# Full attention's blocks: the order of a half-slot's parts, of VectorE's preparations and of ScalarE's evictions

**Profiler page.** The page is one execution under the profiler, slowest core; times in us unless marked ns, Lnnn a source line. Parts: engine busy times, 40 slices in busy tenths (PEclk is TensorE's granted clock), DMA queues, the critical chain, the costliest instruction groups (busy, mean ns, idle before and its releaser), DMA issues. The chain is left out here.

```text
span 3157.5 us, 40143 instructions
## 1 busy us (share of the span) xinstructions
PE 2771.3 (88%) x15402; PEld 2258.1 (72%) x15402; DVE 1610.4 (51%) x1859; ACT 1121.3 (36%) x1862; POOL 1379.2 (44%) x1226
## 2 busy tenths in 40 slices
PE   6989988888889978899889999888888899798996
PEld 4868776666767768777667778677676777687784
DVE  5147536556477352375241665366654863334643
ACT  3024425555345313331111343255552542144211
POOL 4354243322378741165353633533224885303651
PEclk8999999899999989999999999999899999899998
DMA  5252233121344435653233422422113544457432
GB/s 182 81 140 94 81 107 96 61 80 60 105 156 167 143 117 156 199 194 120 76 129 105 129 94 68 129 81 80 61 54 120 184 163 134 137 144 242 138 114 74
DMA packets 393830, 378.41 MB, mean 120 GB/s; under 512 B 90528, under 2 KB 332832, under 8 KB 393632
## 3 DMA queue, kind: packets, MB, share of 16 engines
q1 hardware_dynamic: 356384, 293.97, 31.0%
q10 hardware_dynamic: 37248, 81.80, 7.0%
HBM read 247.70 MB, written 127.99 MB: 119 GB/s over the span
## 5 line engine op out<-in xcount | busy, mean ns | idle before, releaser
L263 PE MATMUL pair<-h_hi,w_hi 128*128 128x512 f32 x1792 | 751.7, 419 | 124.1 <-ACT ev L278 49.9
L243 POOL TENSOR_TENSOR w_hi<-w_stage,masks 128x256 fp32r<-128x256 f32 x432 | 404.8, 967 | 854.6 <-PE pair L263 703.3
L263 PE MATMUL pair<-h_lo,w_hi 128*128 128x512 f32 x1792 | 718.1, 401 | 0.0
L263 PE MATMUL pair<-h_hi,w_lo 128*128 128x512 f32 x1792 | 716.4, 400 | 0.0
L263 PEld LDWEIGHTS pair<-h_hi,w_hi 128*128 128x128 f32 x1792 | 350.6, 196 | 248.8 <-issue 119.2
L263 PEld LDWEIGHTS pair<-h_hi,w_lo 128*128 128x128 f32 x1792 | 348.2, 194 | 78.1
L263 PEld LDWEIGHTS pair<-h_lo,w_hi 128*128 128x128 f32 x1792 | 350.4, 196 | 70.8 <-issue 4.1
L248 POOL TENSOR_TENSOR w_lo<-w_stage,w_hi 128x256 fp32r<-128x256 f32 x432 | 356.3, 856 | 8.5
L278 ACT ACTIVATE ev<-pair 128x512 f32<-128x512 f32 x224 | 132.8, 594 | 530.6 <-PE pair L263 529.9
L214 PE MATMUL pair<-h_hi,w_hi 128*128 128x512 f32 x576 | 182.0, 397 | 42.4 <-DVE h_lo L590 26.3
L1377 ACT ACTIVATE diff_p<-pair,diff_stat 128x1024 f32<-128x1024 f32 x128 | 142.9, 1116 | 197.8 <-DVE diff_stat L1473 193.8
(11 more groups left out here) (281 smaller groups left out, 5061.8 us busy)
## 6 DMA issues: line engine op xcount, KB each, us to landing
w_stage<-in_w_in SPq DMA_DIRECT2D x132, 512.0 KB, 4.2
proj<-ev ACTq DMA_DIRECT2D x132, 512.0 KB, 2.7
gate<-proj SPq DMA_DIRECT2D x48, 512.0 KB, 3.6
prep_x<-proj SPq DMA_DIRECT2D x24, 512.0 KB, 3.5
resid<-xT SPq DMA_DIRECT2D x16, 512.0 KB, 8.3
diff_vx<-proj SPq DMA_DIRECT2D x16, 512.0 KB, 3.3
prep_g<-gc_rows SPq DMA_DIRECT2D x16, 512.0 KB, 5.6
qd_t<-prep_eg SPq DMA_DIRECT2D x16, 512.0 KB, 2.6
```

The source lines that it names most:

```text
L243: last = nc.gpsimd.tensor_tensor(w_hi[s][:, part], w_stage[s][:, part], bcast(ones, PIECE), ALU.mult)
L263: last = nc.tensor.matmul(bank(self.banks[half]), a[s][:, c, :], b[:, c, w], start=(c == 0 and n == 0), stop=(c == KC - 1 and n == 2))
```

**Timings so far.**

| what | value |
|---|---|
| time, median of 3 runs | 3156.85 us (3156.65 to 3158.28) |
| the profiled execution's own time | 3159.4 us |
| its span | 3157.5 us |
| TensorE busy, VectorE, ScalarE, GpSimd | 88%, 51%, 36%, 44% of the span |
| mean granted TensorE clock, whole span | 0.942 |
| full attention's exponentials, both layers | 128 of 1116 ns, from 478.7 us to 2357.8 us of the span |
| first layer, 640 to 720 us | TensorE busy 65.63 us, VectorE 46.23, ScalarE 43.43, GpSimd 25.04; granted clock 0.89 |
| `diff_a_lo<-pair,diff_a_hi` (the low part) on VectorE | 1222 ns each, 64 |

**Reference program.**

```python
def diff_attention(q, k, v, lam, sub_g, lam_init, cos, sin):
    ...
    q = apply_rope(q, cos, sin)
    k = apply_rope(k, cos, sin)
    qb = q.reshape(bsz, nb, B_QBLOCK, B_HEADS, 2, B_QK_DIM).transpose(1, 0, 2, 3, 4, 5)
    scale = B_QK_DIM ** -0.5

    def block(qi):
        s = jnp.einsum('bqhcd,bkhcd->bhcqk', qi, k).astype(jnp.float32) * scale
        p = jax.nn.softmax(s, axis=-1)
        a = p[:, :, 0] - lam * p[:, :, 1]
        return jnp.einsum('bhqk,bkhe->bqhe', a.astype(v.dtype), v)

    o = lax.map(block, qb)
    o = o.transpose(1, 0, 2, 3, 4).reshape(bsz, seq, B_HEADS, B_V_DIM)
    o = rmsnorm(o, sub_g) * (1.0 - lam_init)
    return o.reshape(bsz, seq, B_WIDTH)
```

**Change tried.** Three engines get another order; the operations stay the same. TensorE runs the second part of a half-slot ahead of the transposes at m=2 and 4 (after them at m=0 and 6, as before), and the sum of squares ahead of the parts at m=4. ScalarE turns the values' high part and the logarithm out between the two exponentials, loads the logarithm's table ahead of the first, and copies the rotated inputs at m=3 and 6. VectorE does the rotation in single pieces at m=1, 3, 5, 6, behind the maxima, and moves the values' low part ahead of the second reciprocal. The hunk that only cuts `rotate` in two on VectorE and some context are left out.

```diff
                         scores(n)
+                        if m == 4 and h:
+                            sum_squares(h - 1)
                         side_part(n, 0)
                         if m == 2:
                             turn_values(h)
-                        if m == 4 and h:
-                            sum_squares(h - 1)
+                        if m in (2, 4):
+                            side_part(n, 1)
                         if n:
                             turn(n - 1)
-                        if n % 2 == 0:
+                        if m in (0, 6):
                             side_part(n, 1)
-                        elif n >= 3:
+                        elif n % 2 and n >= 3:
                             sum_values((n - 3) // 2)
...
-                    def to_root(h):
-                        ready_root()
+                    def log_root(h):
                         act.wait_ge(q["total"], START + h + 1)
-                        root(act, R[:], flat(pairs[2]), P, q["log"], h + 1, q["root"])
+                        nc.scalar.activation(R[:], flat(pairs[2]), ACT.Ln, bias=eps, scale=1.0 / P).then_inc(q["log"], 1)
+
+                    def exp_root(h):
+                        act.wait_ge(q["log"], START + h + 1)
+                        nc.scalar.activation(R[:], R[:], ACT.Exp, scale=-0.5).then_inc(q["root"], 1)
...
+                        if m == 4 and h:
+                            ready_root()
                         for c in range(2):
...
-                            if c == 0 and n % 4 == 2:
+                            if c == 0 and m in (2, 6):
                                 side_out(part_of[n, 0][0])
+                            if c == 0 and m == 2:
+                                high_values(h)
+                            if c == 0 and m == 4 and h:
+                                log_root(h - 1)
                         act.wait_ge(q["recip0"], START + n + 1)
...
-                        if m == 2:
-                            high_values(h)
                         if m == 4 and h:
-                            to_root(h - 1)
-                        if n % 4 == 3:
+                            exp_root(h - 1)
+                        if m in (3, 7):
                             side_out(part_of[n, 0][0])
...
-                        if m in (4, 6) and h + 1 < HEADS:
-                            high(h + 1, m // 2 - 2)
+                        if m in (3, 6) and h + 1 < HEADS:
+                            high(h + 1, m // 3 - 1)
...
+                        more = h + 1 < HEADS
+                        if m == 0 and h:
+                            gate_up(h - 1)
+                        if m in (1, 5) and more:
+                            cosine(h + 1, m // 4)
+                        if m in (3, 6) and more:
+                            rotate(h + 1, m // 3 - 1)
+                        if m in (4, 7) and more:
+                            low(h + 1, m // 3 - 1)
                         dve.wait_ge(q["exped"], START + 2 * n + 1)
                         nc.vector.reciprocal(st[:, 3, 0:1], st[:, 2, 0:1]).then_inc(q["recip0"], 1)
-                        if m == 0 and h:
-                            gate_up(h - 1)
-                        if m in (5, 7) and h + 1 < HEADS:
-                            low(h + 1, m // 2 - 2)
-                        if m == 6 and h:
+                        if m == 5 and h:
                             norm(h - 1)
-                        dve.wait_ge(q["exped"], START + 2 * n + 2)
-                        nc.vector.reciprocal(st[:, 3, 1:2], st[:, 2, 1:2]).then_inc(q["recip1"], 1)
-                        dve.wait_ge(q["recip1"], START + n + 1)
-                        nc.vector.tensor_scalar(st[:, 4, 0:1], st[:, 3, 1:2], nlam, None, ALU.mult).then_inc(q["nlam"], 1)
                         if m == 2:
                             ...
+                        dve.wait_ge(q["exped"], START + 2 * n + 2)
+                        nc.vector.reciprocal(st[:, 3, 1:2], st[:, 2, 1:2]).then_inc(q["recip1"], 1)
+                        dve.wait_ge(q["recip1"], START + n + 1)
+                        nc.vector.tensor_scalar(st[:, 4, 0:1], st[:, 3, 1:2], nlam, None, ALU.mult).then_inc(q["nlam"], 1)
...
-                        if m in (3, 5) and h + 1 < HEADS:
-                            rotate(h + 1, m // 2 - 1)
```

More of the change, by code:

```diff
@@ L1398, in _ @@
                                 .then_inc(q["a_hi"], 1)
-                        if n % 4 == 0:
+                        if m in (0, 4):
                             side_out(part_of[n, 0][0])
-                        if m in (4, 6) and h + 1 < HEADS:
-                            high(h + 1, m // 2 - 2)
+                        if m in (3, 6) and h + 1 < HEADS:
+                            high(h + 1, m // 3 - 1)
                         if m == 7:
@@ L1411, in _ @@
                     side_out(tail_half(2))
-                    to_root(HEADS - 1)
+                    ready_root()
+                    log_root(HEADS - 1)
+                    exp_root(HEADS - 1)
                     side_out(tail_half(3))
@@ L1418, in _, with cosine @@
                 def _(dve):
-                    def rotate(h, n, XR=XR):
+                    def cosine(h, n):
                         dve.wait_ge(q[f"x_in{n}"], START + 80 * (h + 1))
@@ L1423, in rotate @@
                         nc.vector.tensor_tensor(x[:], x[:], cos[:], ALU.mult).then_inc(q["cosined"], 1)
+                    def rotate(h, n, XR=XR):
+                        x = X[n][h % 2]
                         dve.wait_ge(q["cosined"], START + 2 * h + n + 1)
@@ L1450, in _ @@
                     for n in range(2):
+                        cosine(0, n)
                         rotate(0, n, XR0[n])
```

**Effect.** Change in run time: -3.3%.

| what | before | after |
|---|---|---|
| time, median (lowest to highest) | 3156.82 us (3156.65 to 3158.28) | 3054.94 us (3046.99 to 3057.38) |
| ratio after / before, 95% interval | | 0.9666 (0.9651 to 0.9680) |
| the profiled execution's own time | 3159.4 us | 3046.99 us |
| its span | 3157.5 us | 3045.1 us |
| first to last exponential, first layer | 478.7 to 808.1 us | 477.8 to 753.5 us |

The kernel is faster by 102 us by the medians and by 105 us by the ratio (0.0334 x 3156.8). The two stages of full attention grew shorter by 53.7 and 52.9 us, 106.6 together.

What follows compares the result with a forecast made beforehand. TensorE was taken to bound full attention. Per layer 29 us of waits plus 17 us of clock, less 6 us taken back, over two layers gave 80 us: 3157 - 80 = 3077 us, range 3052 to 3107.

Steps and rivals of the forecast that it cites:

- What bounds the stage: Full attention, about 320 us per layer: TensorE sets the pace, busy in 65.6 of 80 us of a middle stretch.
- The waits for the values' low part `v_lo` (before the transposes of step m=2) and for the logarithm (before those of m=4): Before the transposes, per layer: four waits fall from 5.5 to 1.3 us, three from 5.3 to 1.2 us.
- The clock: TensorE matmuls behind each of seven long waits per layer run slow: 2.5 us lost each time, 17 us per layer.
- The other VectorE moves are off TensorE's path: VectorE moves other than that of `v_lo`, in full attention: claimed off TensorE's path, with no gain counted for them.
- I take back 6 us per layer for new short waits: Full attention: deduction of 6 us per layer because the VectorE and ScalarE loop runs near TensorE's 8.6 us a step.
- the 29 us of the sum: TensorE's waits at m=2 and m=4, saved per layer: 4 x (5.5 - 1.3) + 3 x (5.3 - 1.2).
- the 92 us of the sum: Full attention, both layers: waits and clock gained, 46 us per layer, before the 6 us per layer taken back.
- The way to slower that was named: Single bank and fuller exponential gap make TensorE wait over 1.6 us in each of 64 steps: 3170 us, chance 0.03.

**Why the prediction was off by 22 us, and where it was right.**

The cause of the gain is that TensorE's idle time in full attention went from 48 to about 11 us per layer, and with it the slow stretches behind it: its busy time for the same matmuls went from 283.0 to 266.0 us in the first layer. Putting matmuls whose result nobody reads into the waits, nothing else moved, gained 27 us, so the slow stretches are a cost of their own. The two stages gave 106.6 us together. The parts, each alone in the kernel before: TensorE's order 60 us, ScalarE's 40 us, VectorE's 33 us; TensorE's and ScalarE's together 82 us; all three 102 us. They are worth less together than the sum of 134, since they shorten the same waits.

- **What bounds the stage: right.** TensorE was said to set the pace and its waits to name the loss. Each order taken alone gained where it shortened TensorE's waits, and after the whole change TensorE is busy in 266 of the stage's 277 us, VectorE in 203 and ScalarE in 183.
- **The waits for the values' low part `v_lo` (before the transposes of step m=2) and for the logarithm (before those of m=4): right, and so are the remainders.** They were to shrink from some 5.4 us to 1.3 us for the bank's eviction and 1.2 us for the mix's low part `a_lo`. The trace has 1.16 us for either (1.70 us for the eviction in the first head). Ahead of m=2's transposes nothing is left of 5.5 us.
- **The clock: the mechanism was right, and the size came out right in part by luck.** The prediction took 2.5 us for each of these seven waits per layer, 17 us in all, lost in matmuls at half pace behind them. TensorE's busy time fell by 17.0 and 16.7 us. In the kernel before, the granted clock of the first layer's stage was at half, 1.2 GHz, for ten stretches, 54.6 us in all, one behind each of the seven waits and of three of 2.57 us for the eviction of bank 7; in the kernel after it was so for one, 3.4 us long, behind a wait of 1.70 us at the start. The pitch of the 512-column matmuls is 0.43 us at 1.2 GHz and 0.23 us at 2.4 GHz, so a bit under half of a slow stretch is lost. Behind the ends of the seven waits the granted clock was at half for another 30.9 us in all, which makes an estimate of 14 us lost, 2.0 us and not 2.5 each (the 2.5 had been read behind one wait, where the slow matmuls run for 5.4 us; behind the seven it is 3.4 to 5.6); the three waits of 2.57 us, to which the prediction gave no clock, add 9.6 us at half clock, by the same estimate some 4.5 us lost; the stretch that stays in the kernel after costs 1.6 us. The Trainium skill (TensorE: Matmul & The Clock Gate, Wait — 56ns, not 53.3ns?) puts start-to-start at the lower clock at 426.7 ns for 512 columns; this trace agrees with its 0.43 us. At the higher clock that section has 215.7 ns, and here the trace has 230 ns; the measurement decides.
- **"The other VectorE moves are off TensorE's path": this step failed.** The rotation, 2.4 us of VectorE in two operations, ran behind the low part and so ahead of the next step's maxima at m=4 and m=6. At m=6 the maxima gate the first exponential, that the eviction of bank 7 behind it, and that TensorE's second part: a wait of 2.57 us, three times per layer, which the waits list had under evictions (9.0 us) and the sum left standing. With the rotation moved beside the exponentials it is 0.19 us. With everything but VectorE's moves (and the copies of ScalarE that follow them) the kernel took 3074.2 us; the moves gave the other 19 us.
- **"I take back 6 us per layer for new short waits": this term failed too.** The loop through VectorE and ScalarE was feared to run near TensorE's pace. Waits after the change are 10.8 us per layer: 8.7 us at the two places that had been counted (1.70 + 3 x 1.16 and 3 x 1.16) and 2.1 us beyond, while the 9.0 us of old eviction waits went. Without VectorE's moves TensorE's idle time fell by 28.1 us in the first layer, close to the 29 us of the sum with nothing taken back.

The waits fell by 37.0 us per layer where 29 - 6 = 23 were forecast: 14 us per layer, which accounts for the 27 us between the 80 forecast and the 107 seen in the two stages of the profiled execution. By the run without VectorE's moves, whose two stages were 84.3 us shorter than before, the 27 us are made up of 22 us from these moves and 12 us wrongly taken back, less 8 us by which that run stayed behind the 92 us of the sum. That its 3074.2 us lie close to the 3077 us forecast for the whole change is thus luck: the 12 us taken back stand against a sum that was some 8 us too high.

The forecast of 3077 us was 22 us too high, and the lower bound of 3052 lies between the median (3054.9) and what the ratio gives (3051.4). The way to slower that was named, a new wait of over 1.6 us at most steps, did not come: no wait of TensorE in full attention was longer than 1.7 us.

Some 5 us of the profiled span's gain lie between the two stages, where no instruction was changed: 1222.5 us before, 1217.2 us after. The traces of five other kernels, each with a part of the change or with the waits filled, have 1215.6 to 1227.0 us for the same stretch, though nothing in it was changed there either, so a difference of 5 us shows no effect of the change. The stretches at half clock in it differ too, 119 us before, 113 us after. What sets them was not tested.

**What to carry to other kernels.**

- Where one engine sets the pace and runs its program in order, look at each long wait and ask which independent work already in its queue stands behind the wait; put it ahead. Then ask what that work itself waits for: here the one PSUM bank that has to be evicted first left 1.16 us of 5.5.
- Sum up all the waits that have one releaser, the short ones too, and follow each back to the engine that began its chain. The preparations on an engine that is half idle were worth 19 us, as the timelines read because they stood between one step's result and the next step's first operation.
- An idle stretch of TensorE is priced with its aftermath: here 37 us of waits per layer carried 17 us of slower matmuls with them. Where waits can only be shortened, how matters: TensorE's order alone took 19.3 us of waits from the first layer and left none over 2.6 us, and 12.7 us of slow matmuls went with them; ScalarE's order alone took 18.0 us and left waits of up to 3.4 us, and only 4.0 us went.

**What the runs showed of the hardware.**

In the full attention of the kernel before, both layers, every wait of TensorE of 3.4 to 6.2 us (fourteen) was followed by a stretch in which the granted clock was half, and so were five of the six of 2.6 us. Behind the sixth, which ends at 2090.7 us, the clock stayed whole:

```profile
2090.00:2100.00 10.00, 9.26 (x53) 7.46 (x54) 6.80 (x11) 7.70 (x13) 3.17 (x5) 1.00 0.68 210
```

Shorter waits are not safe and not certain to cost: with TensorE's and ScalarE's order together, three waits of 2.6 us in the first layer were followed by two stretches of 3.4 us; in the kernel after, of two waits of 1.70 us one was followed by such a stretch, and of twelve of 1.16 us none, so that the granted clock was 0.99 and 1.00 in the two stages. Matmuls whose result is never read held the clock up: 0.99 against 0.92, and 17.1 us off the first stage.
